# A mixture-of-experts block: the next expert's gather and biases move behind the first down piece

**Profile.** The page is one execution under the profiler, slowest core; times in us unless marked ns, Lnnn a source line. Parts: engine busy times, 40 slices in busy tenths (PEclk is TensorE's granted clock), DMA queues, the critical chain, the costliest instruction groups (busy, mean ns, idle before and its releaser), DMA issues.

```text
span 1281.0 us, 14905 instructions
## 1 busy us (share of the span) xinstructions
PE 1229.1 (96%) x6163; PEld 605.3 (47%) x6163; DVE 324.4 (25%) x733; ACT 145.2 (11%) x325; POOL 8.0 (1%) x34
## 2 busy tenths in 40 slices
PE   9999999999999999999998999999998999999986
PEld 8868885758544333334333333433333344333322
DVE  2262234371742211212111111211111131211112
ACT  2223232102210000000000000000000000000001
POOL 1000000000000000000000000000000000000000
PEclk9999999999999999999999999999999999999999
DMA  9953233257489999999999999999999999999996
GB/s 333 315 207 118 80 132 131 99 180 288 172 340 414 426 429 427 427 428 428 428 429 429 428 429 429 427 429 430 427 429 429 428 427 429 426 427 429 427 428 259
DMA packets 60883, 454.69 MB, mean 355 GB/s; under 512 B 7276, under 2 KB 14120, under 8 KB 35112
## 3 DMA queue, kind: packets, MB, share of 16 engines
q1 hardware_dynamic: 58600, 452.49, 86.1%
q10 hardware_dynamic: 2240, 1.58, 0.4%
HBM read 453.00 MB, written 1.05 MB: 354 GB/s over the span
## 4 chain that ended last, share of the span: by engine, by line
PE 71%; DMA 27%; SPq 1%; DVE 1%; issue 0%; ACT 0%; DVEq 0%; ACTq 0%
PE ps L1386 33%; DMA r_odd<-in_w_gu_dram 15%; PE ps L916 13%; DMA ring<-in_w_down_dram 12%; PE ps L1236 4%; PE ps L923 3%; PE ps L1363 3%; PE ps L1379 3%; PE ps L1460 2%; PE ps L969 1%; PE ps L1491 1%; PE ps L1486 1%; PE ps L1136 1%; PE ps L1307 1%; PE ps L1289 1%
## 5 line engine op out<-in xcount | busy, mean ns | idle before, releaser
L1386 PE MATMUL ps<-r_odd,r_memT 128*64 128x512 f32 x1024 | 225.2, 594 | 13.9 <-DMA r_odd<-in_w_gu_dram 13.9
L1386 PE MATMUL ps<-ring,r_memT 128*64 128x512 f32 x1024 | 225.8, 594 | 13.1 <-DMA ring<-in_w_gu_dram 12.4
L1386 PE MATMUL ps<-ring,r_kx 128*64 128x512 f32 x768 | 176.9, 609 | 12.7 <-DMA ring<-in_w_down_dram 12.7
L2082 DVE TENSOR_SCALAR r_ga<-ps 128x512 f32<-128x512 f32 x32 | 22.1, 692 | 637.3 <-PE ps L1386 637.3
L1386 PEld LDWEIGHTS ps<-r_odd,r_memT 128*64 128x64 f32 x1024 | 73.0, 137 | 163.6 <-issue 135.8
L1386 PEld LDWEIGHTS ps<-ring,r_memT 128*64 128x64 f32 x1024 | 71.9, 137 | 161.3 <-issue 135.6
L916 PE MATMUL ps<-r_odd,ring 128*128 128x256 f32 x576 | 128.6, 381 | 0.0
L1386 PEld LDWEIGHTS ps<-ring,r_kx 128*64 128x64 f32 x768 | 55.0, 140 | 131.7 <-issue 108.5
L916 PEld LDWEIGHTS ps<-r_odd,ring 128*128 128x128 f32 x576 | 108.9, 191 | 17.2 <-issue 2.6
L857 ACT ACTIVATE r_ga<-r_ga 128x512 f32<-128x512 f32 x32 | 20.1, 630 | 461.1 <-DVE r_ga L2082 461.1
L1363 PE MATMUL ps<-r_dm,r_x 128*128 128x128 f32 x512 | 65.8, 282 | 0.0
(11 more groups left out here) (358 smaller groups left out, 837.6 us busy)
## 6 DMA issues: line engine op xcount, KB each, us to landing
ring<-in_w_gu_dram SPq DMA_DIRECT2D x61, 2048.0 KB, 27.0
r_odd<-in_w_gu_dram SPq DMA_DIRECT2D x60, 2048.0 KB, 28.2
ring<-in_w_down_dram SPq DMA_DIRECT2D x47, 2048.0 KB, 22.6
r_gbx<-in_w_down_dram SPq DMA_DIRECT2D x15, 2048.0 KB, 28.5
ring<-in_w_in_dram SPq DMA_DIRECT2D x7, 2048.0 KB, 14.0
r_odd<-in_w_gu_dram SPq DMA_DIRECT2D x8, 1024.0 KB, 14.5
ring<-in_w_gu_dram SPq DMA_DIRECT2D x6, 1024.0 KB, 6.8
ring<-in_w_k_x_dram SPq DMA_DIRECT2D x2, 2048.0 KB, 9.5
```

The costliest lines, as they stand in the source:

```text
L1386: last = mm(ps[n * SLOTS:(n + 1) * SLOTS, bk, :], stationary_, moving(n), start=start, stop=stop, skip_group_check=True)
L2082: V.tensor_scalar(gact, ps[:, GBK, :], 7.0, None, ALU.min).then_inc(g_limited, 1)
```

**Starting point.**

| | before |
|---|---|
| median of 3 runs | 1280.13 us (1278.42 to 1282.32) |
| profiled execution: its time, its span | 1282.71 us, 1281.0 us |
| TensorE busy (matmul) | 1229.1 us, 96% of the span |
| VectorE, ScalarE busy | 324.4 us (25%), 145.2 us (11%) |
| idle of TensorE before products with expert weights, ended by a transfer (the costliest groups) | 13.9, 13.1 and 12.7 us |
| chain that ended last, by engine | PE 71%, DMA 27% |
| bytes moved | 454.69 MB, mean 355 GB/s |

**Reference program.**

```python
logits = hf @ w_router + b_router            # 32 experts
top_val, top_idx = lax.top_k(logits, 4); gate = softmax(top_val)
# for each expert e, the tokens xb that chose it:
gu = xb @ w_gu[e] + b_gu[e]                  # w_gu[e]: 1024 x 2048
g, u = minimum(gu[:, :1024], 7), clip(gu[:, 1024:], -7, 7)
y  = ((u + 1) * g * sigmoid(1.702 * g)) @ w_down[e] + b_down[e]   # w_down[e]: 1024 x 1024
out[token] += gate * y
```

**Modification.** The gather and the biases become a function that `down` calls between its two pieces; on VectorE the multiplication of the gathered half goes behind the copy of the turned activations. No instruction is added or dropped.

```diff
-            def down(i, heads_used, odd):
+            def down(i, heads_used, odd, between=lambda: None):
                 for j in range(2):
+                    if j:
+                        between()
                     w = piece_rows(4 + j, heads_used if 4 + j < HEADS else i, odd)
...
                 turn_places()
-                if not (is_block(i, NE - 2) or is_block(i, NE - 1)):
-
-                    pe.wait_ge(place_ready, pair + 2)
-                    pe.wait_ge(xg_ready, i + 2)
-                    gather_half(XBK, odd)
+
+                def gather_and_biases():
+                    if not (is_block(i, NE - 2) or is_block(i, NE - 1)):
+                        pe.wait_ge(place_ready, pair + 2)
+                        pe.wait_ge(xg_ready, i + 2)
+                        gather_half(XBK, odd)
+                    if not is_block(i, NE - 1):
+                        pe.wait_ge(cur_ready, i + 2)
+                        pe.wait_ge(scat_ready, i + 1)
+                        biases()
+
                 pe.wait_ge(h_ready, i + 1)
                 turn_hidden()
-                if not is_block(i, NE - 1):
-
-                    pe.wait_ge(cur_ready, i + 2)
-                    pe.wait_ge(scat_ready, i + 1)
-                    biases()
                 pe.wait_ge(hT_ready, i + 1)
-                down(i, pair, odd)
+                down(i, pair, odd, gather_and_biases)
...
                     pick_expert(i + 1)
+                hidden_turned(i)
                 if not (is_block(i, NE - 2) or is_block(i, NE - 1)):
                     take_half(i + 2, XBK, 1 - buf, odd)
-                hidden_turned(i)
```

**After the run.** Run time stayed within half a per cent, up by 0.46%.

The changed kernel takes 1286.49 us (median of 5 runs, 1284.87 to 1288.05) against 1279.45 us before: a ratio of 1.0046, interval 1.0035 to 1.0057. (The two medians alone give 1.0055; the ratios in this text are estimates with an interval and differ a little from such quotients.) It is slower, and lies outside the range that was forecast.

The account below looks back on a forecast made before the run. The prediction took the weight transfers to bound the expert stage from about 390 us to the last weights; steady state and tail add nothing, the first expert 0.9 us: 1280.1 + 0.9 = 1281.0 us, range 1277.5 to 1284.5.

Parts of the forecast that it names:

- the transfers bind: Expert stage from about 390 us: weight transfers set the time, 29.3 us per expert at 429 GB/s against TensorE's 26.45 us.
- A period below the transfers' 29.3 us costs nothing: Steady state: TensorE's period of about 27.25 us stays below 29.3 us, only turning waiting for weights into waiting for VectorE.
- the copy's wait: Each expert, before the first down piece: TensorE waits about 0.8 us for VectorE's bare copy, as in the last expert.
- The first expert: First down buffer still freed near 394.8 us, second 2.9 us later; the DMA hole grows some 1 us, 0.9 us added.
- The tail stays: After the last weights: no gather and no biases there, so this part was claimed to stay unchanged.
- The counter-case in the forecast: Long chain stretches without DMA wait: TensorE sets them, the copy counts in some 15 experts, 12 us, 1292 us; slower: 0.11.

**Why the prediction was wrong.**

**The main cause.** The forecast was 1281.0 us, within the noise of the kernel before; 1286.49 us were measured. The change lets the stream of weights run dry in two places, in the first expert and near 820 us, because TensorE frees the buffers of the down pieces later and SyncE then has no load left to issue. With the first expert in the old order and the biases back ahead of the copy of the turned activations, everything else as changed, both holes are gone and the kernel takes 1280.41 us beside 1280.66 us for the kernel before; as changed it takes 1287.13 us beside the same runs. With the first expert in the old order but the biases left behind the first down piece, it took 1283.18 us, and the hole near 820 us was there.

**That the transfers bind was right for the kernel before only.** From 430 to 800 us the DMA engines move 428 GB/s in both kernels, and before, TensorE waits 39.0 us for weights. In the changed kernel it waits for none from 360 to 1175 us, and 5.3 us behind that. Until then its own work and the wait for the copy set its pace, and the chain of waits, which names TensorE for 90% of the span, is right so far. Without the waits for weights the expert stage is 871.0 us of TensorE's time before and 911.7 us after: the change used up all of TensorE's slack.

**"A period below the transfers' 29.3 us costs nothing" was the step that failed.** The period is the time from one expert to the next. The forecast compared two averages, 27.25 us for TensorE and 29.3 us for the transfers of an expert, and took the 2.9 us between 26.45 and 29.3 us as slack in every expert, some 90 us in 31 experts. The slack that the trace of before shows is the 39.0 us of waiting for weights, 1.3 us per expert. The period became 27.92 us: the forecast had counted the copy's wait (0.78 us, as it was read from the last expert), but not that transposes, gather and products each take longer in the chain when they change places, 0.7 us in all. By this estimate its own 0.8 us in 31 experts, 25 us, would have fitted into the 39.0 us; 1.47 us in 31 experts, 46 us, does not.

More important, an average below the limit does not keep the queue full at every moment. SyncE issues the loads in a fixed order. From 708 to 790 us it issues five loads per expert, 24.4 us of transfers, and the queue shortens by as much as TensorE's period is longer than that. Then SyncE stands some 25 us at one down buffer; how late TensorE frees it decides. The loads of down buffers landed 19.0, 17.1, 15.1, 13.2 and 11.2 us after their issue in the kernel before, and 20.7, 17.3, 13.9, 10.5 and 7.8 us after it in the changed kernel, where the transfers had run out at 819 us. The clean test is the place of the biases alone, with the first expert in the old order: at a period of 27.92 us the stream fell to 143 GB/s from 816 to 820 us and the kernel took 0.18%, about 2.3 us, longer than before; at 27.07 us it moved 406 GB/s there and nothing was lost. With the old order and the gather doubled (period 28.30 us, still below 29.3 us) the kernel took 1286.07 us against 1280.66 us, but there TensorE waited 1.0 us for weights in all and set the time itself.

**The first expert was seen, and sized wrongly.** The forecast said that the first down buffer would be freed as early as before, the second 2.9 us later, and that 0.9 us would be lost. In the trace the hole is 4.2 us larger than before. The missed term is TensorE's clock: with the gather gone from the gap, TensorE idles 1.89 us for the hidden activations, transposes, idles 0.78 us for the copy, and the granted clock is 0.50, the lower level of 1.2 GHz, through the first down piece, which takes 6.15 instead of 3.65 us. So the first buffer comes 2.7 us late as well and the second 6.0 us late, when the queue is already empty. The Trainium skill, page "TensorE: Matmul & The Clock Gate", section "Part 1: The HAM clock gate", says that an array left idle is throttled to half rate; the trace agrees on the half rate, though the array was not idle in one piece here. With a second, useless gather as filler in that gap the clock stayed at 1.00, and the hole was 1.1 us larger than before: about the 0.9 us of the forecast, which was right for a kept clock. The changed kernel then went from 1.0046 to 1.0030 of the kernel before. With the new order in the first expert alone the cost was 0.11% on average; by their mean clocks, some of those executions seem not to have had the half clock, which no trace shows.

**"The tail stays" was not quite right.** In both traced executions of the changed kernel the last two gate and up pieces take 8.78 us instead of 7.09 us, in the first of them at a granted clock of 0.70. It was 8.61 us with the first expert old, 7.41 us with the biases back as well, and 7.09 us with only the first expert new and with the useless gather added. The whole (5.9 us) is more than the two halves by themselves (1.4 us for the first expert, 2.3 us for the others). The tail does not explain that by itself, as the half with the first expert old has it too, and no run takes it alone; this remains open.

**The counter-case in the forecast** (TensorE sets the long stretches of the chain, 12 us) was nearer than its chance said: TensorE does set the pace up to 1175 us. But the copy's 25.8 us were not added to the time. They took the place of waiting for weights, and what is lost at the end is what the stream lost in its two holes and the tail, 4.2 + 1.7 + 1.7 = 7.6 us by the windows, 7.0 us in the traced stage.

**What to carry to other kernels.**

Take the slack of an engine from the time that it waits in all, and not from the difference of two rates. Where transfers bind and TensorE has slack on average, look for the moments at which the queue of loads is short: the first pieces, and places where the order of issue changes. The time from issue to landing is the margin to read there. Work that sits between two matrix products while another engine finishes their operand is not free to move away: here it hid that engine, and in the first expert it kept TensorE's clock up.

**What the runs showed of the hardware.**

The granted clock of TensorE fell to half around waits of 1.89 and 0.78 us with a 1.13 us transpose between them. In the last expert it fell after a wait of 2.44 us in the changed kernel and did not after one of 2.77 us before, so the length of one wait does not tell whether it falls. In the chain of waits the gather of 16 instructions takes 1.89 us behind the transposes of the places and 2.08 us behind a down piece.
